# Matmuls of several PSUM banks taken in turn under one stationary weight slice

### What is the reference?

```python
proj = h @ w_in[l]
aq, ak, av, dqkv, dgate, dalpha, dbeta = jnp.split(proj, IN_SPLITS, axis=-1)
aq = _rope(aq.reshape(b, s, ATTN_HEADS, ATTN_HEAD_DIM), positions)
ak = _rope(ak.reshape(b, s, ATTN_KV_HEADS, ATTN_HEAD_DIM), positions)
...
conv = lax.conv_general_dilated(qkv, conv_w.reshape(DN_CONV, 1, ch).astype(qkv.dtype),
                                window_strides=(1,), padding=[(pad, pad)],
                                dimension_numbers=('NWC', 'WIO', 'NWC'), feature_group_count=ch)
conv = jax.nn.silu(conv.astype(jnp.float32))
...
q = _l2norm(q) * (DN_HEAD_K ** -0.5)   # k likewise, without the factor
...
q = (h @ w_q).reshape(b, s, CROSS_HEADS, CROSS_HEAD_DIM).astype(jnp.float32)
```

### What was edited?

In all three places the loops are turned round: the slice of the weights is the outer loop, and the 512-token pieces, each with a bank of its own, the inner one. A rope generator covers two pieces (four banks) in one step. A `conv_gen` runs its whole projection as one step and its whole convolution as another, on four banks each, and issues the four evictions behind all matmuls of the step. The query projection of the cross-attention does four banks and then four evictions. The numbers of matmuls and evictions do not change.

```diff
-        def rope_gen(wa, wak, ca, wb, wbk, cb, n4, dst, dkey):
-            pa, pak = bank()
-            pb_, pbk = bank()
-            cs = slice(n4 * 512, (n4 + 1) * 512)
+        def rope_gen(wa, wak, ca, wb, wbk, cb, n4p, dst, dkey):
+            n4s = (2 * n4p, 2 * n4p + 1)
+            pas = [bank() for _ in n4s]
+            pbs = [bank() for _ in n4s]
             for c in range(8):
-                mm(pa, wa[:, c, ca], hT[:, c, cs], c == 0, c == 7, [wak] + hkeys("hT", n4), [pak])
-            for c in range(8):
-                mm(pb_, wb[:, c, cb], hT[:, c, cs], c == 0, c == 7, [wbk] + hkeys("hT", n4), [pbk])
-            yield
...
+                for i_, n4 in enumerate(n4s):
+                    mm(pas[i_][0], wa[:, c, ca], hT[:, c, n4 * 512:(n4 + 1) * 512], c == 0, c == 7, [wak] + hkeys("hT", n4), [pas[i_][1]])
+                for i_, n4 in enumerate(n4s):
+                    mm(pbs[i_][0], wb[:, c, cb], hT[:, c, n4 * 512:(n4 + 1) * 512], c == 0, c == 7, [wbk] + hkeys("hT", n4), [pbs[i_][1]])
+            yield
+            for i_, n4 in enumerate(n4s):
...
+                POOL(lambda e: e.tensor_tensor(out=dst[:, cs], in0=ropeA[i_], in1=ropeB[i_], op=ALU.add), ["ropeA%d" % i_, "ropeB%d" % i_], [dkey])
             yield
...
+            bks = [bank() for _ in range(4)]
+            for c in range(8):
+                for n4 in range(4):
+                    mm(bks[n4][0], wd_[:, c, (m % 4) * 128:(m % 4 + 1) * 128], hT[:, c, n4 * 512:(n4 + 1) * 512], c == 0, c == 7, [wdk] + hkeys("hT", n4), [bks[n4][1]])
             for n4 in range(4):
-                pa, pak = bank()
-                cs = slice(n4 * 512, (n4 + 1) * 512)
-                for c in range(8):
-                    mm(pa, wd_[:, c, (m % 4) * 128:(m % 4 + 1) * 128], hT[:, c, cs], c == 0, c == 7, [wdk] + hkeys("hT", n4), [pak])
-                ACT(lambda e: e.copy(out=xb_[:, 2 + n4 * 512:2 + (n4 + 1) * 512], in_=pa), [pak], [xbk])
-                if n4 % 2 == 1:
-                    yield
+                ACT(lambda e: e.copy(out=xb_[:, 2 + n4 * 512:2 + (n4 + 1) * 512], in_=bks[n4][0]), [bks[n4][1]], [xbk])
+            yield
+            bks = [bank() for _ in range(4)]
+            for j in range(5):
+                for n4 in range(4):
+                    mm(bks[n4][0], dw[:, j, :], xb_[:, n4 * 512 + j:n4 * 512 + j + 512], j == 0, j == 4, [dwk, xbk], [bks[n4][1]])
+            dsto = sq if kind == 2 else pr
             for n4 in range(4):
...
-                if n4 % 2 == 1:
-                    yield
+                ACT(lambda e: e.activation(out=dsto[:, n4 * 512:(n4 + 1) * 512], in_=bks[n4][0], func=AF.Silu), [bks[n4][1]], [sqk if kind == 2 else prk])
+            yield
...
+                bks = [bank() for _ in range(4)]
+                for c in range(8):
+                    for n4 in range(4):
+                        mm(bks[n4][0], w_[:, c, nn * 128:(nn + 1) * 128], h2T[:, c, n4 * 512:(n4 + 1) * 512], c == 0, c == 7, [wk_] + hkeys("h2T", n4), [bks[n4][1]])
                 for n4 in range(4):
-                    pa, pak = bank()
                     cs = slice(n4 * 512, (n4 + 1) * 512)
-                    for c in range(8):
-                        mm(pa, w_[:, c, nn * 128:(nn + 1) * 128], h2T[:, c, cs], c == 0, c == 7, [wk_] + hkeys("h2T", n4), [pak])
```

More of the change, by code:

```diff
@@ L512, in rope_gen @@
             yield
[L513 to L516, removed]
-            yield
-            POOL(lambda e: e.tensor_tensor(out=dst[:, cs], in0=ropeA[i], in1=ropeB[i], op=ALU.add), ["ropeA%d" % i, "ropeB%d" % i], [dkey])
+            for i_, n4 in enumerate(n4s):
+                cs = slice(n4 * 512, (n4 + 1) * 512)
+                DVE(lambda e: e.tensor_tensor(out=ropeA[i_], in0=pas[i_][0], in1=cosT[:, cs], op=ALU.mult), [pas[i_][1], "cosT"], ["ropeA%d" % i_])
+                DVE(lambda e: e.tensor_tensor(out=ropeB[i_], in0=pbs[i_][0], in1=sinT[:, cs], op=ALU.mult), [pbs[i_][1], "sinT"], ["ropeB%d" % i_])
+                POOL(lambda e: e.tensor_tensor(out=dst[:, cs], in0=ropeA[i_], in1=ropeB[i_], op=ALU.add), ["ropeA%d" % i_, "ropeB%d" % i_], [dkey])
@@ L519, in rope_gen @@
             yield
         wk, wkk = wslot()
-        gl_ = [rope_gen(wq0, wq0k, slice(j * 128, (j + 1) * 128), wq1, wq1k, slice(j * 128, (j + 1) * 128), n4, qT[:, j, :], "qT") for j in range(4) for n4 in range(4)]
+        gl_ = [rope_gen(wq0, wq0k, slice(j * 128, (j + 1) * 128), wq1, wq1k, slice(j * 128, (j + 1) * 128), n4p, qT[:, j, :], "qT") for j in range(4) for n4p in range(2)]
         pipeline(gl_, 2)
         load_w(wk[:, :, 0:256], kview(w_inr, 1024, 1280), wkk)
-        gl_ = [rope_gen(wk, wkk, slice(0, 128), wk, wkk, slice(128, 256), n4, kT, "kT") for n4 in range(4)]
+        gl_ = [rope_gen(wk, wkk, slice(0, 128), wk, wkk, slice(128, 256), n4p, kT, "kT") for n4p in range(2)]
@@ L665, in conv_gen @@
             POOL(lambda e: e.tensor_tensor(out=dw, in0=bc(identb.unsqueeze(1), [128, 5, 128]), in1=bc(cwt[:, m, :].unsqueeze(2), [128, 5, 128]), op=ALU.mult), ["cbf", "cwt"], [dwk])
+            bks = [bank() for _ in range(4)]
+            for c in range(8):
+                for n4 in range(4):
+                    mm(bks[n4][0], wd_[:, c, (m % 4) * 128:(m % 4 + 1) * 128], hT[:, c, n4 * 512:(n4 + 1) * 512], c == 0, c == 7, [wdk] + hkeys("hT", n4), [bks[n4][1]])
             for n4 in range(4):
-                pa, pak = bank()
-                cs = slice(n4 * 512, (n4 + 1) * 512)
-                for c in range(8):
-                    mm(pa, wd_[:, c, (m % 4) * 128:(m % 4 + 1) * 128], hT[:, c, cs], c == 0, c == 7, [wdk] + hkeys("hT", n4), [pak])
-                ACT(lambda e: e.copy(out=xb_[:, 2 + n4 * 512:2 + (n4 + 1) * 512], in_=pa), [pak], [xbk])
-                if n4 % 2 == 1:
-                    yield
-            for n4 in range(4):
-                pa, pak = bank()
[L676 to L680, removed]
-                if n4 % 2 == 1:
-                    yield
+                ACT(lambda e: e.copy(out=xb_[:, 2 + n4 * 512:2 + (n4 + 1) * 512], in_=bks[n4][0]), [bks[n4][1]], [xbk])
[5 more added lines that the diff above has]
+            dsto = sq if kind == 2 else pr
+            for n4 in range(4):
+                ACT(lambda e: e.activation(out=dsto[:, n4 * 512:(n4 + 1) * 512], in_=bks[n4][0], func=AF.Silu), [bks[n4][1]], [sqk if kind == 2 else prk])
+            yield
             if kind < 2:
@@ L1083, in build_program @@
                 n = q4 * 4 + nn
+                bks = [bank() for _ in range(4)]
+                for c in range(8):
+                    for n4 in range(4):
+                        mm(bks[n4][0], w_[:, c, nn * 128:(nn + 1) * 128], h2T[:, c, n4 * 512:(n4 + 1) * 512], c == 0, c == 7, [wk_] + hkeys("h2T", n4), [bks[n4][1]])
                 for n4 in range(4):
-                    pa, pak = bank()
                     cs = slice(n4 * 512, (n4 + 1) * 512)
-                    for c in range(8):
-                        mm(pa, w_[:, c, nn * 128:(nn + 1) * 128], h2T[:, c, cs], c == 0, c == 7, [wk_] + hkeys("h2T", n4), [pak])
                     if (n + n4) % 2 == 0:
-                        ACT(lambda e, n=n, cs=cs, pa=pa: e.copy(out=qcT[:, n, cs], in_=pa), [pak], ["qcT%d" % n])
+                        ACT(lambda e: e.copy(out=qcT[:, n, cs], in_=bks[n4][0]), [bks[n4][1]], ["qcT%d" % n])
                     else:
-                        DVE(lambda e, n=n, cs=cs, pa=pa: e.tensor_copy(out=qcT[:, n, cs], in_=pa), [pak], ["qcT%d" % n])
+                        DVE(lambda e: e.tensor_copy(out=qcT[:, n, cs], in_=bks[n4][0]), [bks[n4][1]], ["qcT%d" % n])
         S.barrier()
```

### What does the profiler show before the change?

The page is one execution under the profiler, slowest core; times in us unless marked ns, Lnnn a source line. Parts: engine busy times, 40 slices in busy tenths (PEclk is TensorE's granted clock), DMA queues, the critical chain, the costliest instruction groups (busy, mean ns, idle before and its releaser), DMA issues.

```text
span 2265.1 us, 29279 instructions; the slowest of 8 cores (2256.3 to 2265.1 us)
## 1 busy us (share of the span) xinstructions
PE 1609.5 (71%) x8638; PEld 782.3 (35%) x8638; DVE 782.2 (35%) x1764; ACT 819.1 (36%) x1949; POOL 677.9 (30%) x697
## 2 busy tenths in 40 slices
PE   1196776777857666666766658449765699979998
PEld 1042311233324334444443333224223344434443
DVE  2631100121046666656665643421325211111211
ACT  3200444465535454554544432521625211111111
POOL 0031344231054455555455424200033000110012
PEclk9998755787956665765665658669987799989999
DMA  6202000201000000000000024341260344024421
GB/s 159 69 1 33 1 1 1 38 0 19 2 1 1 1 1 1 1 1 1 2 1 1 1 38 131 74 85 18 38 111 10 61 79 76 38 65 75 75 47 56
DMA packets 36441, 80.13 MB, mean 35 GB/s; under 512 B 3650, under 2 KB 19266, under 8 KB 36162
## 3 DMA queue, kind: packets, MB, share of 16 engines
q0 software_dynamic: 26928, 46.44, 12.7%
q1 hardware_dynamic: 9362, 31.83, 4.3%
HBM read 116.30 MB, written 8.39 MB: 55 GB/s over the span
## 4 chain that ended last, share of the span: by engine, by line
PE 56%; DVE 12%; issue 9%; ACT 8%; DMA 8%; POOL 6%; DVEq 0%; ACTq 0%; POOLq 0%; SPq 0%
PE pb L162 56%; DVE arena L162 12%; ACT arena L162 8%; POOL arena L162 6%; DMA arena<-w_dn 2%; DMA arena<-x 2%; DMA arena<-w_inr 1%; DMA arena<-w_gu 1%; DMA arena<-w_out 1%; DMA arena<-w_cq 0%; DMA arena<-w_ckv 0%; DVEq L156 0%; DMA arena<-g_cross_pre 0%; ACTq L156 0%; ACT L162 0%
## 5 line engine op out<-in xcount | busy, mean ns | idle before, releaser
L162 PE MATMUL pb<-arena 128*128 128x512 bf16 (+8 forms) x8638 | 1609.5, 355 | 645.5 <-DVE arena L162 358.9
L162 PEld LDWEIGHTS pb<-arena 128*128 128x128 bf16 (+4 forms) x8638 | 782.3, 110 | 1472.2 <-issue 926.0
L162 POOL TENSOR_TENSOR arena<-arena 128x256 bf16<-128x256 bf16 (+5 forms) x608 | 627.9, 1061 | 975.7 <-DVE arena L162 409.1
L162 ACT ACTIVATE arena<-pb 128x512 bf16<-128x512 f32 (+3 forms) x453 | 262.4, 611 | 887.4 <-PE pb L162 668.1
L162 DVE TENSOR_TENSOR arena<-pb,arena 128x256 bf16<-128x256 f32 (+2 forms) x560 | 270.5, 506 | 598.6 <-ACT arena L162 476.4
L162 ACT CAST arena<-pb 128x256 bf16<-128x256 f32 (+2 forms) x968 | 310.8, 364 | 303.3 <-PE pb L162 290.8
L162 ACT ACTIVATE arena<-arena 128x512 f32<-128x512 f32 (+4 forms) x291 | 157.8, 551 | 68.9 <-DMA arena<-x 27.2
L162 DVE CAST arena<-pb 128x128 bf16<-128x128 f32 (+2 forms) x356 | 107.7, 333 | 190.0 <-PE pb L162 164.8
L162 DVE SCALAR_TENSOR_TENSOR arena<-pb,arena 128x256 f32<-128x256 f32 (+2 forms) x240 | 144.2, 623 | 54.2 <-ACT arena L162 25.5
L162 DVE SCALAR_TENSOR_TENSOR arena<-arena 128x1024 bf16<-128x1024 f32 (+3 forms) x85 | 97.3, 1148 | 151.2 <-ACT arena L162 139.0
L162 DVE RECIPROCAL arena<-arena 128x1 f32<-128x1 f32 (+1 forms) x102 | 16.8, 165 | 317.6 <-ACT arena L162 317.5
(11 more groups left out here) (14 smaller groups left out, 57.5 us busy)
## 6 DMA issues: line engine op xcount, KB each, us to landing
arena<-w_gu POOLq DMA_DIRECT2D x44, 512.0 KB, 5.7
arena<-x SPq DMA_DIRECT2D x32, 512.0 KB, 3.7
out<-arena SPq DMA_DIRECT2D x16, 512.0 KB, 2.7
arena<-w_inr POOLq DMA_DIRECT2D x6, 1024.0 KB, 15.0
arena<-w_dn POOLq DMA_DIRECT2D x3, 1536.0 KB, 11.5
arena<-w_ckv POOLq DMA_DIRECT2D x4, 1024.0 KB, 11.9
arena<-w_cq POOLq DMA_DIRECT2D x2, 1024.0 KB, 10.1
arena<-w_co POOLq DMA_DIRECT2D x2, 1024.0 KB, 9.4
```

What stands on the lines that cost most here:

```text
L162: bi = getattr(engobj, nm_)(*a_, **k_)
```

### How fast was the old version?

| | before |
|---|---|
| median of 2 runs, slowest core | 2268.72 us (2266.03 to 2271.4) |
| profiled execution | 2266.66 us, span 2265.1 us |
| TensorE busy, matmuls | 1609.5 us (71%), 8638 |
| TensorE weight loads | 782.3 us (35%), 8638 |
| VectorE / ScalarE / GpSimd busy | 782.2 / 819.1 / 677.9 us |
| mean granted TensorE clock, slowest core | 0.79 |
| TensorE in the chain that ended last | 56% |

### What did the forecast say?

Long projections were taken as bound by TensorE, the convolution stage by TensorE plus its block pairs' waits. Reuse about 0, then 24 + 6 - 3 + 2 = 29 us slower: likeliest 2297 us, range 2274 to 2328.

### Did it help?

Run time went up by 1.6%.

| | before | after |
|---|---|---|
| median | 2269.07 us | 2306.45 us |
| ratio, 95% interval | | 1.0164 (1.0151 to 1.0176) |
| span of the slowest core in the profile | 2265.1 us | 2305.1 us |
| span, median of the 8 cores | 2259.8 us | 2294.3 us |
| TensorE busy, matmuls | 1609.5 us, 8638 | 1622.1 us, 8638 |

The kernel became slower by 37 us. In some executions of every kernel here one die or both ran at a lower clock; ratios and intervals leave those out, so for the experiments the ratio and the profiled execution are given, not the median.

A forecast was written before the change was run, and what follows sets the result against it.

The forecast's parts named there:

- Reusing a slice gains about 0 us: Long projections and convolutions: sharing the stationary slice buys nothing, since every matmul keeps its weight load, hidden under matmuls; about 0 us.
- Twelve holes of 2 us, 24 us: DeltaNet blocks: each convolution directly behind its own projection waits for four ScalarE copies, about 2 us per block, 24 us for twelve.
- Bunched SiLUs +6, earlier squares -3: Block pairs: bunched SiLU evictions delay the second block's square, about 1 us per pair, +6 us; the first's hides, perhaps -3.
- Rope's last sums free the next weight loads later, +2 us: Rope projection: its last sums free the next weight loads a little later, costing 2 us.
- The rival, in which the holes drop the clock: Convolution blocks: the 2 us holes lower TensorE's granted clock, twelve adding some 21 us, 2318 us in all.
- The case in which it would not be slower: Block pairs: earlier squares and full-length runs shorten each pair's tail by as much as the copies open; 2268 us.

### Why was the prediction right, and what it undersized?

The forecast was slower by some 29 us (2297 us); measured were 37 us, 2306.45 us. For the DeltaNet blocks alone the sum had 24 + 6 - 3 = 27 us and 27.2 us were measured. That agreement is partly luck: the holes were smaller than forecast, and 2.9 us of longer TensorE time, which the sum did not have, made up for more than half of that. What the forecast missed lies outside the blocks.

**The main cause is the order of steps in the twelve DeltaNet blocks, not the order over banks.** The change puts a block's five-tap convolution directly behind its own projection on TensorE, and all four ScalarE copies that it reads at the projection's end. On the slowest core TensorE then waits 1.64 us in nine of the blocks, 2.12 in one and 1.20 in two, 19.3 us in all; its waits on ScalarE in these blocks rose from 5.0 to 26.4 us, and the stretch, median of the cores, from 204.5 to 231.7 us. With the blocks alone put back as before, the stretch took 202.7 us; with an empty step that let the other block's projection in between, still four banks in turn, 218.2 us; with the old four half steps but each slice shared by two banks, 205.9 us.

**"Reusing a slice gains about 0 us": right.** In the query projection of the cross-attention 187 matmuls of 512 columns took 40.00 us with a new slice each and with one slice for four, at a granted clock of 1.00, which is 2.4 GHz. Every matmul kept its weight load, 8638 before and after. The Trainium skill, "TensorE: Matmul & The Clock Gate", section "Step-by-step: what each phase is for", says that TensorE pulls a weight load ahead of matmuls in flight, where the row groups do not conflict or the load goes to the background weight buffer, so that the next weights load while the present matmul runs; the trace agrees, with 0.214 us a matmul both ways although a load takes 0.09 us on average (782.3 us for 8638).

**"Twelve holes of 2 us, 24 us": right in kind, a little large.** A hole is mostly 1.64 us, since the first copy starts before the projection's last matmul has ended (419.98 against 420.53 us), and in the v blocks eight transposes fill part of every other one, leaving 1.20 us. The twelve make 19.3 us. With the SiLUs of the v blocks, for which the transposes wait 1.21 us in place of 0.39 in each of the two pairs, and two waits of 0.17 and 0.38 us, TensorE's waits on ScalarE grew by 21.4 us.

**"Bunched SiLUs +6, earlier squares -3": right in sum, not in its parts.** The forecast took 1 us for each of six pairs, but only the four pairs of q and k blocks have a square. There the waits on GpSimd's squares went from 16.8 us in eight to 20.2 us in four, +3.4 us: the second block's square is waited for 4.96 to 5.08 us in place of 3.85, 4.8 us in all, and the first block's, waited for 0.25 to 0.37 us before, vanishes from the path, which gives back 1.4 us and not 3. That both differences come to about 3 us is luck.

**"Rope's last sums free the next weight loads later, +2 us": near.** The rotary k projection ran 2.1 us longer and the q projection 0.7 us. Behind the last matmuls two GpSimd sums instead of one stand ahead of the next weight load in GpSimd's queue; on the slowest core the load behind k started 3.57 us after the last matmul in place of 2.21, first before the change, then after (start us, us):

```profile
198.32 1.26 POOL L162 TENSOR_TENSOR arena<-arena 128x512 bf16<-128x512 f32 x1 [2.18 <-DVE arena L162]
199.53 1.79 POOL L162 DMA_DIRECT2D arena<-w_inr  x2
...
200.04 2.67 POOL L162 TENSOR_TENSOR arena<-arena 128x512 bf16<-128x512 f32 x2 [4.28 <-DVE arena L162]
202.66 1.79 POOL L162 DMA_DIRECT2D arena<-w_inr  x2
```

The other 1.0 us of k on that core is TensorE's: its 64 matmuls took 16.48 us in place of 15.46, behind an idle of 9.47 us in place of 8.20.

**What the sum left out.** The stretch of the cross-attention's query projection and attention was given no cost and took 2.6 us more. All eight of its steps end in four evictions that write under one dependency key from two engines, and in the trace each waits for the one before it on the other engine; spread over the projection that was hidden, and at its end it is not. No run put this place or rope back alone. From the last evictions of the kernel after (start us, us, engine):

```profile
1619.88 0.69 DVE L162 CAST arena<-pb 128x512 bf16<-128x512 f32 x1 [3.88 <-PE pb L162]
1620.71 0.59 ACT L162 CAST arena<-pb 128x512 bf16<-128x512 f32 x1 [5.58 <-DVE arena L162]
1621.47 0.69 DVE L162 CAST arena<-pb 128x512 bf16<-128x512 f32 x1 [0.90 <-ACT arena L162]
1622.31 0.59 ACT L162 CAST arena<-pb 128x512 bf16<-128x512 f32 x1 [1.00 <-DVE arena L162]
1623.15 1.02 PE L162 MATMUL pb<-arena 128*128 128x512 bf16 x4 [2.73 <-ACT arena L162]
```

TensorE stood 2.73 us there, 0.93 us before the change:

```profile
1587.94 1.02 PE L162 MATMUL pb<-arena 128*128 128x512 bf16 x4 [0.93 <-ACT arena L162]
```

TensorE's busy time in the DeltaNet blocks also grew by 2.9 us for the same matmuls (167.30 to 170.18 us); 1.7 us of it is the one hole that cost the clock, below. And the DeltaNet recurrence, whose code is unchanged, ran 3.3 us longer on the median core (1.3 to 3.4 us longer in the three experiments, those with holes closed too). Within each run most of the difference between the cores goes with the granted clock: after the change four cores took 697.5 to 697.7 us at a clock of 0.66, three took 701.1 us at 0.64, and the slowest took 704.6 us at 0.63; before it six cores took 696.0 to 696.9 us at 0.65 and two took 699.3 and 701.3 us at 0.64 and 0.63. The slowest core and one at 0.66, kernel after (us, busy and matmuls, clock):

```profile
642.38:1347.00 704.62, 473.59 (x3230) 0.63 0.01 1
641.61:1339.29 697.68, 462.60 (x3230) 0.66 0.01 1
```

So part of the 3.3 us is that more cores ran there at the lower clock of their run; why they did, and the 1.5 us between the shortest times before and after, stays open.

**The rival, in which the holes drop the clock, came in one hole of twelve.** Had every new hole dropped it, the forecast was 2318 us. On the slowest core, behind the first hole 52 matmuls took 11.42 us at a granted 1.00, and behind ten others the clock was 1.00 too. Behind the one of 2.12 us a stretch of 4.30 us had a mean of 0.64, between its two levels of 0.50 (1.2 GHz) and 1.00, and 52 matmuls took 13.09 us instead of 11.42: 1.7 us lost, not 21. Six other cores have the same 2.12 us hole with 13.09 us behind it, and the eighth lost nothing.

**The case in which it would not be slower, shorter tails of the pairs paying for the holes, did not come either:** TensorE's waits in a pair's tail, ahead of the next pair, grew, 4.96 us of idle against 0.25 + 3.85 in the first pair.

### What carries over to other kernels?

Before reordering matmuls to share a stationary slice, see whether matmuls with and without sharing run at different paces in the trace; here they did not, so there was nothing to win. Count a wait only where the work that it waits for is there: four of the six pairs had a square, not all. A loop turned round so that several banks finish together also moves every eviction to the end of the step: look at what stands next on TensorE and whether it reads those evictions. In a two-generator pipeline, the number of steps is part of the schedule; merging two steps into one can set a consumer directly behind its producer.

### What was unexpected of the hardware?

Four ScalarE evictions of 128x512 back to back took 2.05 us, 0.51 us each, where a single one takes 0.59 us, so a bunch is slightly cheaper than its parts. Holes of 1.64 us and less, eleven within 230 us, left the granted clock at 1.00, while 4.96 us brought it to 0.50. The hole of 2.12 us went both ways: on the slowest core it was followed by a stretch at 0.64 and 13.09 us for 52 matmuls, while on core 5 of the same run a hole of 2.12 us was followed by 52 in 11.42 us:

```profile
458.62 11.42 PE L162 MATMUL pb<-arena 128*128 128x512 bf16 x52 [2.12 <-ACT arena L162]
```

After the 17.39 us idle ahead of the first block, 32 matmuls took 9.90 us, 3.0 us over the pace of 0.216 us (352 SwiGLU matmuls in 76.15 us); before the change the first 104 took 24.76 us, 2.3 us over. Both began at a granted clock of 0.50 (410.6 to 414.0 us after, 409.2 to 412.5 us before). On core 5 of the kernel after the same 32 took 8.40 us, on core 1 10.02 us, so the price of a cold start varies between cores that do the same work.
